# Spacing sixteen heavy input-projection blocks among 82 light ones in one weight queue, on eight cores

## The edit

The same 82 turned halves stand between the same 16 `u` halves, and the last `u` half keeps place 97 of the list. The numbers between them become 1, 3, 4, 4, 5, 5, 5, 5, 8, 7, 7, 7, 7, 7, 7. Places of the `u` halves before: 0, 6, 12, 18, 24, 30, 36, 42, 48, 55, 62, 69, 76, 83, 90, 97; after: 0, 2, 6, 11, 16, 22, 28, 34, 40, 49, 57, 65, 73, 81, 89, 97. Four jobs of turned halves, not five, then end before the second side of `u` begins. The small steps that are hung on `u` places move along: the transposed parameters from 12 to 11, the magnitudes from 27 to 25, the angles from 50 to 42, the first of the folds from 70 to 62. Loads follow the list, so the slices of `x` are asked for earlier too.

```diff
-BETWEEN = (5, 6)
-SIDE_JOBS = BETWEEN[0]
+GAPS = (1, 3, 4, 4, 5, 5, 5, 5, 8, 7, 7, 7, 7, 7, 7)
+SIDE_JOBS = sum(GAPS[:PER_SIDE]) // PER_SIDE
...
-                side = sided // PER_SIDE
-                ev.append(("u", h, side, sided % PER_SIDE))
-                sided, h, room = sided + 1, h + 1, BETWEEN[side]
+                ev.append(("u", h, sided // PER_SIDE, sided % PER_SIDE))
+                sided, h, room = sided + 1, h + 1, GAPS[sided] if sided < len(GAPS) else 0
...
-PK_AT = U_HALVES[2]
+PK_AT = U_HALVES[3]
 SINES_AT = PK_AT
-MAGS_AT = (U_HALVES[4] + 3, U_HALVES[5] + 1, U_HALVES[5] + 4, U_HALVES[6] + 1)
-ANGLES_AT = (U_HALVES[8] + 2, U_HALVES[8] + 5, U_HALVES[9] + 2, U_HALVES[9] + 5)
+MAGS_AT = (U_HALVES[5] + 3, U_HALVES[6] + 1, U_HALVES[6] + 4, U_HALVES[7] + 2)
+ANGLES_AT = (U_HALVES[8] + 2, U_HALVES[8] + 5, U_HALVES[8] + 8, U_HALVES[9] + 3)
...
-    return (U_HALVES[11] + 1, U_HALVES[11] + 5, U_HALVES[12] + 3, U_HALVES[13] + 1)[kt] if kt < EARLY else \
+    return (U_HALVES[10] + 5, U_HALVES[11] + 2, U_HALVES[11] + 7, U_HALVES[12] + 3)[kt] if kt < EARLY else \
         U_END + 3 + 3 * (kt - EARLY)
```

## The program it belongs to

```python
proj = jnp.einsum('bld,dn->bln', x, w_in)
u_a, z_a, b_c, c_c, h_c, z_c, g_a, g_c = jnp.split(proj, SPLIT_POINTS, axis=-1)
y_a, hr, hi = ssm_branch(u_a, h0_re, h0_im, a_re, a_im, log_dt, b_re, b_im, c_re, c_im, d, w_glu)
y_a = (y_a * jax.nn.silu(z_a)) @ w_out_a
y_c, new_buf = conv_branch(b_c, c_c, h_c, conv_buf, conv_w)
y_c = (y_c * jax.nn.silu(z_c)) @ w_out_c
merged = jax.nn.sigmoid(g_a) * y_a + jax.nn.sigmoid(g_c) * y_c
out = merged @ w_o
r = (DN_ALPHA * x + out).astype(jnp.float32)   # then LayerNorm
```

## Where the time went without the edit

| | before |
|---|---|
| median of 3 runs | 468.53 us |
| profiled execution | 468.44 us; span of its slowest core 466.4 us |
| busy | PE 397.3 us (85%), DVE 178.9, ACT 90.5, POOL 53.3 |
| turned products of `xo` (L715) | 4608, 179.2 us |
| `u` products (L539, L540, L541) | 90 of each with `xh` or `xl`, 37.8 + 36.3 + 36.3 us |
| split of a `u` half | ACT `wh` 1055 ns, then DVE `wl` 1240 ns |
| weights | 232 loads of 512 KB; 129.28 MB over all queues |
| the stretch 350 to 440 us | PE busy 71.21 of 90.00 us, DMA share 0.99, 330 GB/s |

### Its profile

How to read it: one execution, slowest core, us unless ns; L and a number is a source line. 1 busy time by engine, 2 the same in 40 slices (tenths; PEclk the granted TensorE clock), 3 DMA queues, 4 the chain that set the end, 5 groups by cost and what they waited for, 6 DMA issues and landing times.

```text
span 466.4 us, 17137 instructions; the slowest of 8 cores (455.1 to 466.4 us)
## 1 busy us (share of the span) xinstructions
PE 397.3 (85%) x7993; PEld 359.6 (77%) x7993; DVE 178.9 (38%) x398; ACT 90.5 (19%) x133; POOL 53.3 (11%) x118
## 2 busy tenths in 40 slices
PE   1979999999998999989979888886987878779891
PEld 0858878888887888878868877876886767779891
DVE  2122231121349855451246676878632011011006
ACT  3015223323353228002303100010000000002003
POOL 3710486000000030000820000000000000000000
PEclk9989999999998999999989899999889989988886
DMA  7999999868888687777888799999889999999921
GB/s 184 329 321 305 321 300 280 285 221 264 273 276 264 198 289 237 275 273 266 279 271 246 276 341 333 283 307 303 259 262 319 338 320 327 316 353 316 335 86 56
DMA packets 37916, 129.28 MB, mean 277 GB/s; under 512 B 5293, under 2 KB 6320, under 8 KB 37840
## 3 DMA queue, kind: packets, MB, share of 16 engines
q1 hardware_dynamic: 37296, 127.89, 84.2%
q0 software_dynamic: 112, 0.20, 0.2%
q10 hardware_dynamic: 438, 0.12, 0.1%
HBM read 127.31 MB, written 0.88 MB: 275 GB/s over the span
## 4 chain that ended last, share of the span: by engine, by line
PE 77%; issue 9%; DMA 6%; DVE 4%; SPq 2%; ACT 1%; DVEq 0%
PE ps L715 53%; PE ps L539 6%; PE ps L540 6%; PE ps L541 6%; DMA raw<-in_w 6%; PE ps L655 2%; SPq L502 1%; PE ps L724 1%; PE ps L673 1%; PE ps L597 1%; SPq L505 1%; DVE wl L957 1%; PE ps L683 1%; ACT wh L785 0%; PE ps L637 0%
## 5 line engine op out<-in xcount | busy, mean ns | idle before, releaser
L715 PE MATMUL ps<-xo,raw 128*64 128x80 f32 (+1 forms) x4608 | 179.2, 237 | 11.9 <-issue 10.9
L715 PEld LDWEIGHTS ps<-xo,raw 128*64 128x64 f32 x4608 | 170.4, 139 | 22.9 <-issue 20.3
L715 PE MATMUL ps<-sgc,raw 128*64 128x80 f32 x1024 | 44.0, 253 | 8.1 <-issue 8.0
L715 PEld LDWEIGHTS ps<-sgc,raw 128*64 128x64 f32 x1024 | 42.3, 154 | 9.3 <-issue 9.3
L957 DVE TENSOR_TENSOR wl<-raw,wh 128x1024 fp32r<-128x1024 f32 x16 | 19.8, 1240 | 63.3 <-ACT wh L785 63.1
L539 PE MATMUL ps<-wh,xh 128*128 128x512 f32 x90 | 37.8, 420 | 5.0 <-DVE wl L957 5.0
L541 PE MATMUL ps<-wh,xl 128*128 128x512 f32 x90 | 36.3, 403 | 0.0
L540 PE MATMUL ps<-wl,xh 128*128 128x512 f32 x90 | 36.3, 403 | 0.0
L785 ACT ACTIVATE wh<-raw 128x1024 fp32r<-128x1024 f32 x16 | 16.9, 1055 | 85.9 <-DMA raw<-in_w 85.9
L539 PEld LDWEIGHTS ps<-wh,xh 128*128 128x128 f32 x90 | 17.4, 194 | 10.4 <-DVE wl L957 5.5
L715 PE MATMUL ps<-ya,raw 128*64 128x80 f32 x512 | 20.0, 242 | 5.8 <-issue 5.8
(11 more groups left out here) (213 smaller groups left out, 420.9 us busy)
## 6 DMA issues: line engine op xcount, KB each, us to landing
raw<-in_w SPq DMA_DIRECT2D x232, 512.0 KB, 6.9
xraw<-in_xp SPq DMA_DIRECT2D x8, 384.0 KB, 11.5
xo<-in_xo SPq DMA_DIRECT2D x4, 260.0 KB, 10.6
out_y<-y_out SPq DMA_DIRECT2D x4, 160.0 KB, 1.9
b_sm<-in_b_sm SPq DMA_DIRECT2D x1, 512.0 KB, 11.6
c_sm<-in_c_sm SPq DMA_DIRECT2D x1, 512.0 KB, 5.9
pk_dram<-pkT POOLq DMA_DIRECT2D x1, 96.0 KB, 6.9
rows<-pk_dram POOLq DMA_DIRECT2D x2, 48.0 KB, 8.5
```

The source lines that it names most:

```text
L715: ins = pe.matmul(out[at:at + WIDE, :], raw[:, slot, kk * P + at:kk * P + at + WIDE], src[:, first + kk, own], start=first + kk == 0, stop ...
```

## A guess before measuring

PE was taken to set the pace up to the last u half (about 224 us), except the loads in the first 67 us. Of 5 us gained early 4 were kept: 468.5 less 4 gives 464.5 us, range 459 to 469.5.

## On the chip

The edit cost 2.1% of the run time.

The kernel became slower: 477.63 us, the median of 4 runs (476.14 to 479.72), beside 469.58 us for the kernel before. The ratio is 1.0209, with a 95% interval of 1.0114 to 1.0303, so about 9.8 us were lost (0.0209 of 469.58). In some executions four of the cores showed a lower clock: the ratios go by the other executions, the tables that compare kernels by the cores 0 to 3, and the last two experiments have no ratio, as only one execution of the kernel before beside them was free of it.

A forecast was written before the change was run, and what follows sets the result against it.

The forecast's parts named there:

- the list of all waits up to 224 us: PE's waits before the change, up to the last u half at about 224 us: 6.7 us in all.
- some return elsewhere: Up to 224 us, some of PE's 6.7 us of waits were to come back at other places; 4 us were taken.
- a gain of 5: Start of the list, to about 67 us: 2.3 us less work done 2.7 us later, 5 us gained.
- The second `u` half was to start at about 22.4 us: At place 2, after its x slice at 19.28 us and the splits; before, it began at 28.65 us.
- the sum for the 5 us: Fifth u half with 17 turned ones done at 64.4 us, against four with 20 at 67.1: 2.3 plus 2.7 us.
- The part behind the last `u` half was to stay as it was: After about 224 us list and ring are as before, so that part was to be the same and merely shift.
- The way to slower that was named: Late ring shortage or angle collision loses the 4 us and as much again, about 473 us; slower by over 2%: 0.04.
- The ring running empty late: Ring, blocked earlier by the change, runs empty late; one of two alternatives leading to about 473 us.
- the 300 that had been feared: With eight and seven turned halves behind each u half, a 14 us period needs about 300 GB/s, near the saturated 312.
- VectorE's angles did collide with the splits: VectorE's angles collide with the second side's first splits; the other alternative leading to about 473 us.

The follow-up runs named there:

- the last two experiments: The changed kernel with splits 6 places ahead only from place 57 on, 466.76 us; the same with the angles at 44, 47, 51 and 54, 464.62 us.

## Looking back

### Why the prediction was wrong

The prediction was 464.5 us, 4 us faster, within 459 to 469.5; the kernel took 477.63, beside 469.58 before.

Some words first. PE works through one list of weight blocks. Sixteen of them are `u` halves: 24 long products each, for which ScalarE must first make a high part `wh` of the weight and VectorE a low part `wl` (the split). The others are turned halves, 32 short products without a split; eight of them are a job, which VectorE or ScalarE evaluates when it ends. Angles, folds and tables are small steps of the SSM branch on the same engines. The change set the `u` halves closer together at the start of the list and further apart behind it. What a stretch from one `u` half's start to the next took more than its pieces is the time from start to start less 5.86 us for the `u` half, 1.163 for each turned half, 0.65 for an angle or magnitude step and 0.93 for a fold.

**The main cause: the splits of three late `u` halves stood behind other work in the queues of ScalarE and VectorE.** In the changed kernel the `u` halves at places 73, 81 and 89 of the list come soon after a job's evaluation, a fold or the tables of the SSM branch, and ScalarE and VectorE take all this in the order of their lists. PE stood idle 2.43, 3.86 and 1.57 us in front of the three, and with the products at the lower clock behind the waits the three stretches, each from one `u` half to the next, took 10.3 us more than their pieces, where the stretches that end with the same `u` halves had taken 0.8 us before. With the splits listed 6 places ahead of their `u` half instead of 3 on the second side of `u` (from place 40 on), and nothing else changed, the kernel took 466.6 us against 466.06 for the kernel before (ratio 1.0015, where the change alone had 1.0209), and the three stretches were left with 1.1 us. With the same done only behind the angles (from place 57 on) it took 466.76 us, where the one comparable run of the kernel before beside it took 467.24. With only the convolution's taps, 2.7 to 3.7 us of VectorE each time, computed in front of the job's end instead of behind it, the ratio fell to 1.0062 (468.28 us).

**The second cause: the four angle steps.** Between the 9th and the 11th `u` half PE took 6.1 us more than the pieces need, and 2.7 before (medians of four cores, as all these). VectorE waited 4.11 us for a split that stood on ScalarE behind the first sines, and the second angles stood behind it. With the splits ahead from place 57 on and the angles moved to 44, 47, 51 and 54 as well, the two stretches had 0.4 us left.

**The step that failed.** The prediction took the list of all waits up to 224 us, let "some return elsewhere" and kept 4 us of a gain of 5. The part of the list behind the first 67 us was thus priced at about 1 us of new waits. From the 9th `u` half to the 16th it cost 13.0 us more than before (16.1 against 3.1 beyond its pieces). That price was not worked out. The profile before had VectorE busy 55 of 99 us from 125 to 224 us, but such a total says nothing of the order: an engine with much of its time free makes another wait when the needed item stands behind 7.6 us of work that can begin only when a job ends (164.04 to 171.60 us in the slowest core). The diff moved the `u` halves and the small steps against the ends of the jobs, and this had to be followed place by place.

**What held.** The second `u` half was to start at about 22.4 us and started at 20.27; the work of the first 65 us was to be 5 us ahead, and at the 9th `u` half it was 3.9 us ahead. (In the sum for the 5 us, a `u` half in place of three turned ones is 2.45 us of work, 5.9 less 3 times 1.15, and not 2.3; that changes little.) With the early spacing alone and the late places as before, the kernel was faster than before, 463.66 us against 466.06 (ratio 0.9946, 0.9908 to 0.9983). The part behind the last `u` half was to stay as it was, and most of the loss was indeed there when that half began, 8.7 us on the cores 0 to 3; but from its start to the end of the span the same cores took 250.6 us (median) and 247.3 before, in one execution of each. Why is open.

**The way to slower that was named** had two branches, at 473 us together. The ring running empty late did not happen: the DMA engines were as idle from 125 to 224 us as before (0.79 against 0.77), they moved 239 GB/s and not the 300 that had been feared, and the waits ended with VectorE. VectorE's angles did collide with the splits, but that was the smaller loss, some 3.4 us; the convolution, the tables and the `zc` job had not been thought of.

### What to carry to other kernels

When work is reordered between engines that take their lists in order, write down for each item that the busiest engine waits for what stands in front of it in each list, and which event that can begin with; the busy share of the feeding engine doesn't show it. A feeding step whose input is there early, as a split of a weight, belongs ahead of steps that wait for the busy engine itself; here three more places of lead on the second side were worth 9.1 us. The lead has a limit: with 6 places at the angles too, VectorE stood 11.90 us in front of a split whose weight had not landed, and the stretch with the angles lost 7.9 us instead of 4.3. Small steps that hang on the places of a moved item need the same look, as they can collide at their old places as well as at the new ones.

### What the runs showed of the hardware that was not expected

Products behind a wait of PE can run at the lower of its two clock levels, but they did not always, and this did not always cost time. In the changed kernel PE waited 3.86 to 5.41 us in front of the 14th `u` half, by core, and the 24 products behind took 7.1 to 8.5 us on all eight cores, where 5.8 us is usual; in the slowest core the granted clock was 0.50 from 194.5 to 197 us, and products of 512 columns stood at 0.63 us in the records against 0.40. Behind the 1.57 us in front of the 15th they took 5.8 us on every core. Behind the 1.58 to 2.43 us in front of the 13th they took 7.3 to 7.4 us on four cores and 5.8 on the other four; yet from there to the 14th it was 20.11 or 20.12 us on all eight. VectorE's `wl` set that end, so the slow products only stood in the place of a longer wait (3.86 to 3.90 us instead of 5.40). Why four cores fell to the lower clock there and four did not stays open.

A gain on most cores need not show in the time: with the splits ahead behind the angles and the angles moved as well, the cores 0 to 5 took 445.9 to 455.5 us (457.6 to 465.0 in a run of the kernel before), but the time was 465.01 us, set by a core at a granted clock of 0.93. Whether the denser work lowers the clock of the cores 6 and 7 stays open.
